# Eight x tiles asked for at once, first slots on other PSUM banks, and rotary tables made early and kept once

## The diff under test

x goes into eight buffers for the first eight tiles (five of them where the first bias table comes later), and into three after that. The first 20 transposed tiles go into the OB banks, and the v blocks 0 to 2 into SC. In slots 0 to 7 k and q are copied one step sooner. Two angle blocks take 11 VectorE operations each: the first ahead of the first normalisation, the second in slots 1 to 3; the sines come after slot 3 and are stored once, and the dilated stage reads each table row for four groups of partitions. The loads of the first bias table wait for the normalisation of tile 7, those of the second go behind the load of v in slots 9 and 10.

```diff
+def x_buf(t):
+    return t if t < 8 else (t - 8) % 3
+def x_last(t):
+    return t - 8 if t < 11 else t - 3
...
-    cs_d = nc.dram_tensor("cs_keep", [NG, 4, 32, 2, 512], F32).ap()
+    cs_d = nc.dram_tensor("cs_keep", [2, 4, 32, 2, 512], F32).ap()
...
+                with ExitStack() as phx:
+                    xe = [sb(phx, f"xe{i}", [128, D], F32) for i in range(5)]
                 bias0 = sb(phn, "bias0", [128, 2, 4, NA_TAB], F32)
...
+        def t_ring(t):
+            return (OB, ob) if t < 20 else (PJ, pj)
+        def v_ring(n):
+            return (SC, sc) if n < 3 else (PJ, pj)
...
             def load_norm_x(t):
                 if t < NT:
-                    i = xr.take(w, t)
-                    e.dma_start(out=xb[i][:], in_=x_d[t * 128:(t + 1) * 128, :]).then_inc(x_in[i].up(("x", t), by=16), 16)
+                    i = x_buf(t)
+                    w.wait_ge("free", "x", x_last(t))
+                    e.dma_start(out=xall[i][:], in_=x_d[t * 128:(t + 1) * 128, :]).then_inc(x_in[i].up(("x", t), by=16), 16)
...
             def keep_cs(half, tab):
                 w.wait_ge("cso", half, tab)
-                for q in range(4):
-                    src = cst_out[2 * half + tab][32 * q:32 * q + 32, :].unsqueeze(1).broadcast_to([32, 4, 512])
-                    e.dma_start(out=cs_d[2 * q + half, :, :, tab, :].rearrange("r f j -> f r j"), in_=src).then_inc(
-                        cso_out.up(("cs_kept",), by=16), 16)
+                e.dma_start(out=cs_d[half].rearrange("q f a j -> (q f) a j")[:, tab, :], in_=(rc, ang)[tab][half][:]).then_inc(
+                    cso_out.up(("cs_kept",), by=16), 16)
...
+                if p == 0:
+                    w.wait_ge("an", 7)
...
-                    e.dma_start(out=cs[i][:, :, :], in_=cs_d[n].rearrange("r f a t -> (r f) a t")).then_inc(cs_in[i].up(("cs", dc), by=16), 16)
+                    e.dma_start(out=cs[i][:, :, :], in_=cs_d[n % 2, n // 2].unsqueeze(0).broadcast_to([4, 32, 2, 512])).then_inc(cs_in[i].up(("cs", dc), by=16), 16)
...
             load_norm_x(0)
+            e.dma_start(out=cst[:], in_=cst_d[:, :]).then_inc(const_in.up(("const",), by=16), 16)
+            load_pos(0)
...
-            for t in range(1, 7):
+            for t in range(1, 8):
                 load_norm_x(t)
+            load_pos(1)
...
-                if m == 9:
-                    load_bias(1, 0)
                 if 3 <= m < 11:
                     load_v(m - 3)
-                if m == 9:
-                    load_bias(1, 1)
...
-                if m < 7:
+                if m in (9, 10):
+                    load_bias(1, m - 9)
+                if m < 6:
                     for j in range(4):
-                        load_norm_x(4 * (m + 1) + j + 3)
-                if m < 2:
-                    load_bias(0, m)
-                if m == 3:
+                        load_norm_x(4 * (m + 1) + j + 4)
+                if m in (1, 2):
+                    load_bias(0, m - 1)
+                if m == 4:
+                    for half in range(2):
+                        for tab in range(2):
+                            keep_cs(half, tab)
+                if m == 28:
...
-                if m in (10, 13):
-                    load_pos((m - 10) // 3)
-                if 18 <= m < 22:
-                    keep_cs((m - 18) // 2, m % 2)
...
-                if t == 1:
+                if t == 0:
                     e.dma_start(out=wqk[0][:], in_=wN_d[0].rearrange("p (k n) -> p k n", k=8)).then_inc(wqk_in[0].up(("wqk", 0), by=16), 16)
-                if t == 4:
+                if t == 2:
                     e.dma_start(out=wv[:], in_=wNV_d.rearrange("p (k n) -> p k n", k=8)).then_inc(wv_in.up(("wv",), by=16), 16)
...
-                if m == 2:
+                if m == 5:
                     e.dma_start(out=wqk[1][:], in_=wN_d[1].rearrange("p (k n) -> p k n", k=8)).then_inc(wqk_in[1].up(("wqk", 1), by=16), 16)
...
             def transpose_norm(t):
-                bk = banks[PJ + pj.take(w, "T", t)][:, :].bitcast(BF16)
+                first, ring = t_ring(t)
+                bk = banks[first + ring.take(w, "T", t)][:, :].bitcast(BF16)
...
             def proj_v(n, i):
-                bk = banks[PJ + pj.take(w, "V", n, i)]
+                first, ring = v_ring(n)
+                bk = banks[first + ring.take(w, "V", n, i)]
...
                     for tab in range(2):
-                        e.activation(out=cst_out[2 * half + tab][:], in_=(rc, ang)[tab][half][:], func=AF.Sin).then_inc(
+                        e.activation(out=(rc, ang)[tab][half][:], in_=(rc, ang)[tab][half][:], func=AF.Sin).then_inc(
...
-                if m == 17:
+                if m == 3:
                     tables()
...
+            for step in range(11):
+                angles(0, step)
             for t in range(5):
                 norm(t)
...
-                    if 12 <= m < 18:
-                        angles((m - 12) // 3, 4 * (m % 3) + i)
-                    if m < N_NA and i == (2 if m < 8 else 1):
+                    if 8 <= m < N_NA and i == 1:
                         k_out(m)
...
+                    if m < 8 and i == 1:
+                        k_out(m)
+                    if 1 <= m < 4:
+                        angles(1, 4 * (m - 1) + i)
```

More of the change, by code:

```diff
@@ L252, in build_program @@
     p_d = din("p", [256, SEQ], F32)
-    pos_d = din("pos", [1, SEQ], I32)
+    pos_d = din("pos", [2, 128, 512], I32)
     cst_d = din("cst", [128, 4], F32)
@@ L290, in build_program @@
             PT = [sb(mix, f"PT{i}", [128, 2, 512], BF16) for i in range(4)]
+            with ExitStack() as pht:
+                ang = [sb(pht, f"ang{i}", [128, 512], F32) for i in range(2)]
+                rc = [sb(pht, f"rc{i}", [128, 512], F32) for i in range(2)]
             recip = [sb(mix, f"recip{i}", [128, 512], F32) for i in range(2)]
@@ L312, in build_program @@
                 vv = [sb(phn, f"vv{i}", [128, 4, 192], BF16) for i in range(6)]
+                with ExitStack() as pha:
+                    posi = [sb(pha, f"posi{i}", [128, 512], I32) for i in range(2)]
+                    kf = sb(pha, "kf", [128, 512], F32)
+                    ki = sb(pha, "ki", [128, 512], I32)
                 bz = [sb(phn, f"bz{i}", [128, 2, 480], F32) for i in range(2)]
                 osb = [[sb(phn, f"osb{hi}_{i}", [128, 512], F32) for i in range(2)] for hi in range(2)]
[L315 to L322, removed]
             with ExitStack() as phd:
@@ L335, in build_program @@
         bias = [bias0, bias1]
+        xall = xb + xe
         late = [sb(es, f"slot{i}", [128, 4096], BF16) for i in range(4, NSLOT)]
@@ L366, in build_program @@
         dmask_in = sem("dmask_in")
-        pos_in = sem("pos_in")
-        x_in = [sem(f"x_in{i}") for i in range(3)]
+        pos_in = [sem(f"pos_in{i}") for i in range(2)]
+        x_in = [sem(f"x_in{i}") for i in range(8)]
         wqk_in = [sem(f"wqk_in{i}") for i in range(2)]
@@ L399, in build_program @@
         pj = Ring("pj", 2, at)
-        xr = Ring("x", 3, at)
         anr = Ring("an", 2, at)
@@ L438, in load_pos @@
             def load_pos(half):
[L439 to L445, removed]
+                e.dma_start(out=posi[half][:], in_=pos_d[half]).then_inc(pos_in[half].up(("pos", half), by=16), 16)
             def keep_cs(half, tab):
                 w.wait_ge("cso", half, tab)
-                for q in range(4):
-                    src = cst_out[2 * half + tab][32 * q:32 * q + 32, :].unsqueeze(1).broadcast_to([32, 4, 512])
-                    e.dma_start(out=cs_d[2 * q + half, :, :, tab, :].rearrange("r f j -> f r j"), in_=src).then_inc(
-                        cso_out.up(("cs_kept",), by=16), 16)
+                e.dma_start(out=cs_d[half].rearrange("q f a j -> (q f) a j")[:, tab, :], in_=(rc, ang)[tab][half][:]).then_inc(
+                    cso_out.up(("cs_kept",), by=16), 16)
             def load_bias(p, hi):
@@ L518, in sp_program @@
             load_norm_x(0)
+            e.dma_start(out=cst[:], in_=cst_d[:, :]).then_inc(const_in.up(("const",), by=16), 16)
+            load_pos(0)
             e.dma_start(out=identb[:], in_=identb_d[:, :]).then_inc(ident_in.up(("ident",), by=16), 16)
             e.dma_start(out=gmix[:], in_=grows_d[0:1, :].partition_broadcast(128)).then_inc(gmix_in.up(("gmix",), by=16), 16)
-            for t in range(1, 7):
+            for t in range(1, 8):
                 load_norm_x(t)
-            e.dma_start(out=cst[:], in_=cst_d[:, :]).then_inc(const_in.up(("const",), by=16), 16)
+            load_pos(1)
             for m in range(N_NA + NLAG + 1):
@@ L536, in sp_program @@
                     load_v(m - 1)
-                if m < 7:
+                if m in (9, 10):
+                    load_bias(1, m - 9)
+                if m < 6:
                     for j in range(4):
-                        load_norm_x(4 * (m + 1) + j + 3)
-                if m < 2:
-                    load_bias(0, m)
-                if m == 3:
```

(41 more changed lines are left out.)

## What the kernel has to compute

```python
a = rms_norm(h, g_mix)                      # x is 4096 x 1024, f32
qa, ka, va, qd, kd, vd, gate_na, gate_dil = split(a @ w_in)
y_na = neighborhood_attention(qa, ka, va, rpb)            # 8 heads, 8x16 window, relative bias
y_dil = dilated_attention(rotary(qd, positions), rotary(kd, positions), vd)   # 12 heads, dilations 1, 4, 16
h = h + (sigmoid(gate_na) * (y_na @ w_na) + sigmoid(gate_dil) * (y_dil @ w_dil)) @ w_out
h = h + square(relu(rms_norm(h, g_mlp) @ w_up)) @ w_down
h = h + sigmoid(rms_norm(h, g_ple) @ w_g) * (p @ w_p)
out = rms_norm(h, g_final)
```

## The kernel as it stood

| what | us |
|---|---|
| time, median of 3 | 2338.66 |
| the profiled execution's own time | 2340.39 |
| its span, core 7 (slowest of 8; 2293.9 to 2339.3) | 2339.3 |
| TensorE (PE) busy over the span | 2124.5 (91%) |
| PE busy from 0 to 20 us | 4.05 |
| PE busy from 20 to 40 us | 8.86 |
| PE busy from 40 to 60 us | 16.72 |
| PE busy from 200 to 225 us | 15.32 |
| PE busy from 350 to 400 us | 45.57 |
| PE busy from 450 to 500 us | 28.92 |

### One profiled run, no edit

The page is one execution under the profiler, slowest core; times in us unless marked ns, Lnnn a source line. Parts: engine busy times, 40 slices in busy tenths (PEclk is TensorE's granted clock), DMA queues, the critical chain, the costliest instruction groups (busy, mean ns, idle before and its releaser), DMA issues.

```text
span 2339.3 us, 36672 instructions; the slowest of 8 cores (2293.9 to 2339.3 us)
## 1 busy us (share of the span) xinstructions
PE 2124.5 (91%) x12464; PEld 1039.9 (44%) x12464; DVE 1040.0 (44%) x1480; ACT 823.6 (35%) x1352; POOL 672.4 (29%) x673
## 2 busy tenths in 40 slices
PE   4777788768988887999999999999999999999898
PEld 2333444335554553444444444444444444444343
DVE  4554867634864563423423422432432432431424
ACT  4445777414344363222322321321321331330322
POOL 4441323754466323202302401401401400400301
PEclk9988989889998998999999999999999999999999
DMA  7635998587767648744655565565574674464543
GB/s 213 194 86 140 184 225 169 120 145 167 159 146 163 135 127 280 218 172 145 190 223 163 168 242 166 154 242 143 170 250 154 144 274 154 135 239 160 147 154 99
DMA packets 155973, 406.92 MB, mean 174 GB/s; under 512 B 77072, under 2 KB 101648, under 8 KB 126992
## 3 DMA queue, kind: packets, MB, share of 16 engines
q1 hardware_dynamic: 82000, 350.55, 45.1%
q0 software_dynamic: 6208, 37.23, 11.1%
q10 hardware_dynamic: 67584, 16.79, 4.6%
HBM read 370.44 MB, written 67.11 MB: 187 GB/s over the span
## 4 chain that ended last, share of the span: by engine, by line
PE 73%; DMA 8%; issue 5%; DVE 4%; ACT 3%; POOL 3%; SPq 3%; DVEq 0%; ACTq 0%; POOLq 0%
PE bank L1097 19%; PE bank L1111 19%; PE bank L1125 5%; PE bank L1135 4%; PE bank L1058 4%; PE bank L1063 4%; DMA s_cs<-cs_keep 3%; PE bank L947 3%; PE bank L857 2%; PE bank L1071 2%; PE bank L933 2%; PE bank L867 2%; DMA y_keep<-s_yst 2%; SPq L507 2%; DVE s_bz L1429 1%
## 5 line engine op out<-in xcount | busy, mean ns | idle before, releaser
L1111 PE MATMUL bank<-s_slot,s_uT 128*128 128x512 bf16 x2048 | 443.3, 379 | 0.0
L1097 PE MATMUL bank<-s_cT,s_slot 128*128 128x512 bf16 x1792 | 387.9, 379 | 0.0
L1111 PEld LDWEIGHTS bank<-s_slot,s_uT 128*128 128x128 bf16 x2048 | 200.4, 98 | 241.6
L790 POOL TENSOR_SCALAR s_stat<-s_stat 128x1 f32<-128x1 f32 x96 | 27.7, 289 | 950.3 <-ACT s_junk L1316 947.4
L1603 DVE TENSOR_TENSOR s_uT<-s_sg 128x512 bf16<-128x512 f32 x256 | 177.2, 692 | 269.2 <-ACT s_sg L1349 269.2
L1316 ACT ACTIVATE s_junk<-s_hh 128x1024 bf16<-128x1024 f32 x96 | 101.3, 1055 | 547.4 <-DVE s_hh L1581 513.5
L1581 DVE TENSOR_TENSOR s_hh<-bank,s_hh 128x512 f32<-128x512 f32 x128 | 88.3, 690 | 417.0 <-PE bank L1111 373.6
L1097 PEld LDWEIGHTS bank<-s_cT,s_slot 128*128 128x128 bf16 x1792 | 175.3, 98 | 211.4
L1349 ACT ACTIVATE s_sg<-bank 128x512 f32<-128x512 f32 x256 | 152.8, 597 | 302.1 <-PE bank L1097 298.6
L709 POOL TENSOR_TENSOR s_AB<-s_t 128x512 bf16<-128x512 f32 x96 | 170.3, 1795 | 172.3 <-DVE s_t L1487 132.4
L933 PE MATMUL bank<-s_aT,s_wdl 128*128 128x512 bf16 x768 | 194.0, 400 | 18.1 <-DVE s_t L1487 13.4
(11 more groups left out here) (105 smaller groups left out, 2657.5 us busy)
## 6 DMA issues: line engine op xcount, KB each, us to landing
s_slot<-wSb SPq DMA_DIRECT2D x192, 1024.0 KB, 6.2
wSb<-wS POOLq DMA_DIRECT2D x24, 1024.0 KB, 13.4
s_cs<-cs_keep SPq DMA_DIRECT2D x48, 512.0 KB, 6.2
s_xb<-x SPq DMA_DIRECT2D x32, 512.0 KB, 5.1
s_hh<-x SPq DMA_DIRECT2D x8, 2048.0 KB, 16.9
out<-s_hh SPq DMA_DIRECT2D x32, 512.0 KB, 8.9
s_bias<-rpbx SPq DMA_DIRECT2D x8, 1472.0 KB, 15.9
aT_keep<-s_aT SPq DMA_DIRECT2D x8, 1024.0 KB, 8.4
```

Of the source, the lines that this page charges most:

```text
L1097: m = e.matmul(bk[:, :], lhsT=wu[:, fc % 4, kc, :], rhs=(cT if g < NG - 1 else mxT)[:, kc, :], start=(kc == 0), stop=(kc == 7))
L1111: m = e.matmul(bks[tt][:, :], lhsT=uT[:, fc, tt * 128:(tt + 1) * 128], rhs=wd[:, k, :], start=(fc == 0), stop=(fc == 31))
```

## Expected

TensorE, busy for 91% of the span, was taken as the limit, with gains only where it was not busy. The terms 13 + 10 + 7 + 4 - 4 - 5 made 25 us faster, 2314 us, range 2290 to 2336.

## Timing with the edit

The edit cost 2.7% of the run time.

| | before | after |
|---|---|---|
| median of 4 runs, us | 2350.18 | 2400.35 |
| ratio after / before, 95% interval | | 1.0268 [1.0235, 1.0301] |
| the profiled execution, us | 2340.39 | 2398.41 |
| its span on the slowest core, us | 2339.3 (core 7) | 2397.3 (core 1) |

The kernel became slower, by 2.7%. The medians also hold executions that were disturbed; the ratio leaves these out.

A forecast was written before the change was run, and what follows sets the result against it.

The forecast's parts named there:

- The step of the prediction that failed: Whole span: the change acts only where TensorE is not busy, 0 to 225 and 290 to 335 us; order unchanged behind 560.
- The prediction's own case for a slower kernel: First eight loads delay the weights, tables delay the first tile, the later bias load holds slot 4, nothing made up: 2350 us.
- Half of the 26.4 us for which the transposes waited for tiles, 13 us: At the start: eight x loads at once bring tiles sooner and save about half of the transposes' waits, 13 us.
- Some 10 of the 25 us of waits for the copies of q and k: Slots 0 to 8, v projection: other banks and sooner copies of q and k save some 10 us of waits.
- 7 us from loading v ahead of the bias: At the single 9.7 us wait for vv, behind a queued bias load: loading v first saves 7 us.
- 4 us from storing the tables once: Where fourfold table stores held SyncE's queue: storing once gives back at most 6.5 us, some 4 us.
- The bound of 6.5 us: The most that storing the tables once could give back, as TensorE was busy 43.50 of 50 us there.
- 4 us lost to the table operations ahead of the first normalisation: At the start: 11 table operations take about 6.7 us, part of it behind x and the positions; 4 us lost.
- the 6.7 estimated: Time in us of the 11 table operations ahead of the first normalisation, by the bias addition's 1.21 us for two.
- 5 us taken off for a lower clock: No place named: a denser TensorE may be granted a lower clock, 5 us lost.

## Review

### Why the prediction was wrong

The main cause of the slower kernel is one line: the load of the rotary tables for the dilated stage, rewritten as a broadcast of 4 repeats of 32 rows with the 4 outermost. Where little else was moved, that form kept the DMA share at 0.25, with four packets in flight and not 16, and VectorE waited 154.9 us for tables in place of 41.5. The dilated stage took 510.9 us for 409.2. The same form put alone into the kernel before made it take 2438.89 us (ratio 1.0436), and 2441.8 us (1.0425) where it read four separate copies, so reading the same bytes again is not the cause. With the load alone written as four loads of 32 rows in the changed kernel the time was 2310.71 us for 2400.35.

The step of the prediction that failed is that the change acts only in the first 225 us and from 290 to 335 us, where TensorE was not busy, and that behind 560 us the order of work stays as it is. The order did stay, but the form of a transfer in that later stage had changed, and it was given no price. It cost 101.7 us, between 362 and 873 us. The load was on the page before, with 48 issues of 512 KB that landed in a median of 6.2 us, and it stood for 3% of the chain that ended last, the largest DMA there: reason enough to ask what its new form would do. The prediction's own case for a slower kernel (2350 us, by late weights and tables) lay at the start of the span as well, and that was the wrong place too.

The other terms, one by one:

- Half of the 26.4 us for which the transposes waited for tiles, 13 us: wrong. That wait rose to 36.9 us, and slot 4 began its attention at 92.2 us for 92.3 before (median of the cores 89.5 for 93.3). DMA moved 212 GB/s over this stretch, for 215 before. The longest piece of the chain there is a load of the first eight, 23.59 us from 8.08 us, and loads into the three buffers follow with 11.83 and 10.90 us, at 55.70 and 76.93 us; the positions for the tables, two loads of 256 KB, are now asked for there too. So the start seems bound by what DMA delivers and, from tile 8 on, by the three buffers again. This was read from the trace and not tried.
- Some 10 of the 25 us of waits for the copies of q and k: too small, and only the later slots gained. In the first four slots these waits fell from 4.8 us to nothing, but the wait for tiles grew by about as much there (26.4 to 32.0), so little came of it. In the slots 4 to 8 they fell from 20.6 to 7.0 us, and these slots took 90.4 us for 108.0. The other banks and the sooner copies were not tried apart.
- 7 us from loading v ahead of the bias: right; the wait fell from 9.7 to 1.7 us, and slot 9 took 7.3 us for 17.2.
- 4 us from storing the tables once: too small. The slots 18 to 23, where the stores had been, took 44.0 us (249.9 to 293.9) for 55.3 (283.8 to 339.1), 11.3 us less; the sines that stood ahead of the stores left these slots too. The bound of 6.5 us came from a window of 50 us that left out the first 16 us of these slots.
- 4 us lost to the table operations ahead of the first normalisation: the eleven took from 7.08 to 13.57 us, 6.5 us, near the 6.7 estimated, but the first normalisation began at 13.48 us for 11.95, and slot 4 was not late.
- 5 us taken off for a lower clock: wrong in sign. From slot 4 to the dilated stage the granted clock rose from 0.91 to 0.97, and PE's busy time fell from 251.59 to 239.86 us with the same work; its idle time fell from 63.4 to 30.0 us. So what was forecast as a loss was a gain of 11.7 us.

From slot 4 to the dilated stage the slowest cores gained 45.1 us (the eight cores a median of 32), more than the 25 forecast for the whole: 17.6 us in the slots 4 to 8, 9.9 in slot 9, 6.3 in the slots 10 to 17, which the work on the angles had left, 11.3 in the slots 18 to 23 and nothing behind them. With the load repaired the profiled span was 2298.7 us for 2339.3, but the timed ratio, 0.9887 with an interval from 0.9762 to 1.0012, does not by itself show a gain. The single parts of the change were not tried one by one, so this division is by place and not by cause. That 2310.71 us lies close to the forecast 2314 us is luck in good part: at the start next to nothing came for 13 us, and the stores and the clock gave more than was counted.

### What to carry to other kernels

When a diff rewrites a transfer, compare its outermost dimension and not only its bytes: the same 512 KB as 128 rows and as 4 repeats of 32 rows differed by some 100 us over 48 loads here. One load for each group of partitions, or copies kept in the shape that is read, avoided all or most of that. And list every line of the diff that changes a form, also in stages that the change is not about, and give each a price from its own row before summing.

### What the runs showed of the hardware

- A load with 4 as its outermost dimension held the DMA share at 0.25 to 0.26 and moved 89 to 104 GB/s when it was nearly alone, whether its source was one place read four times or four separate places; mostly four packets were in flight then. Its pieces in the chain lasted up to 28.91 us, while the pieces of the load of the same bytes as 128 rows lasted up to 19.71 us. That load landed in a median of 6.2 us, and each of the four loads of 32 rows in a median of 4.3 us.
- A late table cost more than its wait: in the dilated stage PE's idle time grew by 85.8 us, and the same products then took 15.9 us more at the lower granted clock. In a run of the kernel before whose load named four padded copies, PE stood still from 581 to 584 us and was granted 0.50 to 0.52 of its clock, the 1.2 GHz level, from 584 to 590 us. By the Trainium skill, TensorE: Matmul & The Clock Gate, "Part 1: The HAM clock gate", the clock is throttled when the array has been idle; these windows agree. Not each pause was followed by it: in the kernel before, PE worked for 0.63 us from 590 to 594 us and had its full clock from 594 us on.
